# Down projection of a hybrid layer: four sums of activation blocks made by accumulating DMAs

## The diff under test

- When gate and up are multiplied, two of the four quarters of each tile pair are stored to DRAM with their signs turned (`turned`), except of the last pair.
- With the signs turned, each of T1 to T4 is a sum, up to its own sign. For the first group VectorE still makes them, with an addition. For the other four groups SyncE loads a base block into each sum's place (`load_bases`), and GpSimd issues a DMA that adds a second block to it: from DRAM for T1 and T3, from the place of T1 for T2 and of T2 for T4 (`add_block`). The 16 VectorE sums of these groups are gone.
- The issues of T1, T3 and T2 stand between GpSimd's low parts of a group's second weight piece, that of T4 ahead of the next piece. Each issue waits for the transfer that it builds on.
- Blocks with a turned sign (B11, T2, T3, B22) get it back in ScalarE's copy (scale -1) and in VectorE's low part (`scalar_tensor_tensor`, times -1, minus the high part). The order of the seven in a group is a little different (T3 ahead of T2, and T4's high part later).
- VectorE's low part of T2 waits until T4's accumulation is over, as it overwrites the block that is read.

```diff
+        def turned(c, q):
+            return c + 1 < N_GU and quarter(q)[1] == c % 2
...
+            def load_bases(g):
+                for j, h, t in ((T1, 0, 1), (T3, 0, 1), (T2, 1, 1), (T4, 1, 0)):
+                    r0 = (4 * g + 2 * h) * P
+                    sp.dma_start(down_raw(g, j), f_dram[r0:r0 + 2 * P, t * HALF:(t + 1) * HALF].rearrange(
+                        "(k p) t -> p k t", p=P)).then_inc(t_base, 16)
...
             load_f(1)
+            sp.wait_ge(prod_done, PB_DOWN)
+            load_bases(1)
             for g in range(GROUPS - 1):
                 for d in (2 * g + 2, 2 * g + 3):
                     sp.wait_ge(prod_done, duo_done(d - 2, 1, 6))
...
+                    elif g + 2 < GROUPS:
+                        load_bases(g + 2)
...
             def down_high(g, j):
                 if j in (T1, T2, T3, T4):
-                    act.wait_ge(down_t, 4 * g + {T1: 1, T2: 2, T3: 3, T4: 4}[j])
+                    if g:
+                        act.wait_ge(t_sum[j], 16 * g)
+                    else:
+                        act.wait_ge(down_t, {T1: 1, T2: 2, T3: 3, T4: 4}[j])
...
-                act.activation(down_hi(g, j), down_raw(g, j), ACT.Copy).then_inc(down_hi_ready, 1)
+                act.activation(down_hi(g, j), down_raw(g, j), ACT.Copy,
+                               scale=-1.0 if j in NEGATED else 1.0).then_inc(down_hi_ready, 1)
...
+            def add_block(g, j):
+                if j in (T1, T3):
+                    h = int(j == T3)
+                    r0 = (4 * g + 2 * h) * P
+                    pool.wait_ge(t_base, 64 * g)
+                    src = f_dram[r0:r0 + 2 * P, h * HALF:(h + 1) * HALF].rearrange("(k p) t -> p k t", p=P)
+                else:
+                    pool.wait_ge(t_sum[T1 if j == T2 else T2], 16 * g)
+                    src = down_raw(g, T1 if j == T2 else T2)
+                pool.dma_start(down_raw(g, j), src, accum_op=ALU.add).then_inc(t_sum[j], 16)
...
             def duo_low(d):
...
+                if d and d % 2 == 0:
+                    add_block(d // 2, T4)
...
                     pool.tensor_tensor(duo_low_at(d, i), raw, duo_hi(7 * d + i), ALU.subtract).then_inc(piece_lo, 1)
+                    if d % 2 and d + 1 < DUOS:
+                        for j in {1: (T1, T3), 4: (T2,)}.get(i, ()):
+                            add_block(d // 2 + 1, j)
...
             def down_lo(g, j):
...
                 if j in (T1, T2, T3, T4):
-                    dve.wait_ge(down_t, 4 * g + {T1: 2, T2: 4, T3: 3, T4: 4}[j])
-                tt_(down_low(g, j), down_raw(g, j), down_hi(g, j), SUB).then_inc(down_lo_ready, 1)
+                    if g:
+                        dve.wait_ge(t_sum[{T1: T2, T2: T4}.get(j, j)], 16 * g)
+                    else:
+                        dve.wait_ge(down_t, {T1: 2, T2: 4, T3: 3, T4: 4}[j])
+                if j in NEGATED:
+                    dve.scalar_tensor_tensor(down_low(g, j), down_raw(g, j), -1.0, down_hi(g, j), MUL, SUB
+                                             ).then_inc(down_lo_ready, 1)
+                else:
+                    tt_(down_low(g, j), down_raw(g, j), down_hi(g, j), SUB).then_inc(down_lo_ready, 1)
...
-                        last = (((down_lo, T1), (down_lo, T2), (down_lo, T3), (down_lo, T4)) if g == 0 else
-                                ((down_lo, T2), (down_lo, T3), (down_lo, T4), None))
+                        first = ((None, None, None, None), (None, None, (down_lo, B11), (down_lo, B21)),
+                                 ((down_lo, B22), (down_lo, T1), (down_lo, T3), None))
+                        other = (((down_lo, B11), None, None, None), ((down_lo, B21), (down_lo, B22), None, None),
+                                 ((down_lo, T1), (down_lo, T3), None, None))
+                        last = ((down_lo, T2), (down_lo, T4), None, None)
```

More of the change, by code:

```diff
@@ L69 @@
              + [(T4, k) for k in range(KH)])
-DOWN_LOWS = (B11, B21, B22, T1, T2, T3, T4)
+DOWN_LOWS = (B11, B21, B22, T1, T3, T2, T4)
+NEGATED = (B11, T2, T3, B22)
 FIRST_HIGHS = (B11, B21, T1, T2, T3, T4, B22)
@@ L431, in hybrid_layer @@
         down_t, down_hi_ready, down_lo_ready = sem("down_t"), sem("down_hi_ready"), sem("down_lo_ready")
+        t_base, t_sum = sem("t_base"), {j: sem(f"t_sum{j}") for j in (T1, T2, T3, T4)}
         last_in, t_hi_ready, t_lo_ready = sem("last_in"), sem("t_hi_ready"), sem("t_lo_ready")
@@ L637, in load_f @@
                 if g:
-                    sp.wait_ge(down_t, 4 * g)
+                    sp.wait_ge(down_t, 4)
                     sp.wait_ge(down_lo_ready, 7 * (g - 1) + (3 if g > 1 else 5))
@@ L704, in load_last_f @@
             def load_last_f():
-                sp.wait_ge(down_t, 4 * GROUPS)
                 sp.wait_ge(down_lo_ready, 7 * (GROUPS - 1) + 3)
@@ L1434, in _ @@
                     down_high(g + 1, B22)
+                if r == 3 and group:
+                    down_high(g + 1, T4)
                 if u and duo:
@@ L1440, in _ @@
                 if group:
-                    for j in ((B11,), (T1,), (T2, T3, T4), ())[r]:
+                    for j in ((B11,), (T1,), (T3, T2), ())[r]:
                         down_high(g + 1, j)
@@ L2121, in times @@
                 dve.wait_ge(f_scaled, 4 * c + q)
-                tt_(at_quarter(gs, q), at_quarter(gs, q), x, MUL).then_inc(f_ready, 1)
+                if turned(c, q):
+                    dve.scalar_tensor_tensor(at_quarter(gs, q), at_quarter(gs, q), -1.0, x, MUL, MUL).then_inc(f_ready, 1)
+                else:
+                    tt_(at_quarter(gs, q), at_quarter(gs, q), x, MUL).then_inc(f_ready, 1)
             def scale_up(c):
@@ L2153, in up_take, with down_sum @@
                 dve.wait_ge(f_scaled, 4 * c + C21)
-                tt_(b2(at_quarter(gs, C21)), couple(qb), b2(at_quarter(gs, C21)), MUL).then_inc(c_taken, 1)
-                dve.wait_ge(c_taken, 4 * p + C21)
[L2157 to L2165, removed]
+                out = b2(at_quarter(gs, C21))
+                if turned(c, C21):
+                    dve.scalar_tensor_tensor(out, couple(qb), -1.0, out, MUL, MUL).then_inc(c_taken, 1)
+                else:
+                    tt_(out, couple(qb), out, MUL).then_inc(c_taken, 1)
+                dve.wait_ge(c_taken, 4 * p + C21)
+            def down_sum(j):
+                dve.wait_ge(h_out, 16 * KD)
+                dve.wait_ge(f_in[0], 16)
                 if j != T1:
-                    dve.wait_ge(f_in[1], 16 * (g + 1))
+                    dve.wait_ge(f_in[1], 16)
                 if j in (T2, T4):
-                    dve.wait_ge(down_t, 4 * g + {T2: 1, T4: 2}[j])
-                if g == 0 and j == T4:
+                    dve.wait_ge(down_t, {T2: 1, T4: 2}[j])
+                if j == T4:
                     dve.wait_ge(down_lo_ready, 1)
-                a, b = {T1: (f_block(0, 1), f_block(0, 0)), T2: (f_block(1, 1), down_raw(g, T1)),
-                        T3: (f_block(1, 1), f_block(0, 1)), T4: (f_block(1, 0), down_raw(g, T2))}[j]
-                tt_(down_raw(g, j), a, b, SUB).then_inc(down_t, 1)
+                a, b = {T1: (f_block(0, 1), f_block(0, 0)), T2: (f_block(1, 1), down_raw(0, T1)),
+                        T3: (f_block(1, 1), f_block(0, 1)), T4: (f_block(1, 0), down_raw(0, T2))}[j]
+                tt_(down_raw(0, j), a, b, ADD).then_inc(down_t, 1)
             def down_lo(g, j):
@@ L2237, in _ @@
                 if c == 4:
-                    down_sum(0, T1)
-                    down_sum(0, T2)
+                    down_sum(T1)
+                    down_sum(T2)
                 if c == 5:
-                    down_sum(0, T3)
+                    down_sum(T3)
                     down_lo(0, B11)
                 if c == 6:
-                    down_sum(0, T4)
+                    down_sum(T4)
                     down_lo(0, T1)
```

## The program it belongs to

```python
n2 = rmsnorm(h, g_ffn[l])
h = h + (jax.nn.silu(n2 @ w_ffn_gate[l]) * (n2 @ w_ffn_up[l])) @ w_ffn_down[l]
...
y = rmsnorm(h, g_final)
```

## The kernel as it stood

| what | us |
|---|---|
| time, median of three (lowest to highest) | 1256.5 (1253.31 to 1257.98) |
| profiled execution, its time | 1256.12 |
| its span | 1254.3 |
| TensorE busy | 1222.4 (97%) |
| VectorE busy | 882.0 (70%) |
| GpSimd busy | 629.8 (50%) |
| ScalarE busy | 454.4 (36%) |

### One profiled run, no edit

One profiled execution on the slowest core, in us unless ns is written; L12 is line 12 of the kernel. 1 busy time (PEld: TensorE's weight loads), 2 busy tenths in 40 slices (PEclk: granted clock), 3 DMA queues, 4 the chain that ended last, 5 costly groups with the idle time before them and its releaser, 6 DMA issues.

```text
span 1254.3 us, 21565 instructions
## 1 busy us (share of the span) xinstructions
PE 1222.4 (97%) x8924; PEld 1211.9 (97%) x8924; DVE 882.0 (70%) x1058; ACT 454.4 (36%) x658; POOL 629.8 (50%) x380
## 2 busy tenths in 40 slices
PE   7999999999999999999999999999999899999997
PEld 7999999999999999999999999999999899999996
DVE  6795698828646545685765587775765899889645
ACT  5613311425222234543333343433343342334322
POOL 2322112121222122456666676666666988988824
PEclk9999999999999999989999999999999999999997
DMA  9269522155154454313223322132312732242203
GB/s 329 89 148 168 112 96 65 60 122 165 47 176 138 133 163 155 113 35 98 73 77 130 102 69 85 52 102 70 101 40 99 251 127 69 103 137 69 68 2 139
DMA packets 142987, 137.24 MB, mean 109 GB/s; under 512 B 10640, under 2 KB 123408, under 8 KB 142896
## 3 DMA queue, kind: packets, MB, share of 16 engines
q1 hardware_dynamic: 141744, 135.90, 35.7%
q10 hardware_dynamic: 1152, 0.06, 0.1%
HBM read 99.02 MB, written 33.65 MB: 106 GB/s over the span
## 4 chain that ended last, share of the span: by engine, by line
PE 82%; DVE 11%; issue 4%; ACT 1%; DMA 1%; POOL 1%; SPq 0%; DVEq 0%; POOLq 0%; ACTq 0%
PE psum L939 34%; PE psum L748 29%; PE psum L997 11%; PE psum L1014 2%; DVE acc L1582 2%; DVE S L1582 2%; DVE low_of L1582 1%; DVE raw_at L1582 1%; PE psum L768 1%; DVE sc_a L1582 1%; DVE sc_b L1582 1%; DMA xs<-in_x_turned 1%; PE psum L1030 1%; PE psum L860 1%; POOL w_lo L1481 1%
## 5 line engine op out<-in xcount | busy, mean ns | idle before, releaser
L1481 POOL TENSOR_TENSOR w_lo<-stage,w_hi 128x1024 fp32r<-128x1024 f32 (+1 forms) x44 | 106.5, 2422 | 385.3 <-ACT w_hi L1072 374.1
L939 PE MATMUL psum<-low_of,w_hi 128*128 128x264 f32 x1176 | 239.1, 285 | 0.0
L939 PEld LDWEIGHTS psum<-low_of,w_hi 128*128 128x128 f32 x1176 | 182.7, 188 | 0.0
L748 PE MATMUL psum<-x_hi,w_hi 128*128 128x352 f32 x720 | 155.0, 324 | 1.1 <-DVE UP L1582 0.5
L748 PE MATMUL psum<-x_hi,w_lo 128*128 128x352 f32 x720 | 154.2, 323 | 0.0
L748 PE MATMUL psum<-x_lo,w_hi 128*128 128x352 f32 x720 | 154.2, 323 | 0.0
L1582 DVE TENSOR_TENSOR acc<-psum,acc 128x528 f32<-128x528 f32 (+2 forms) x164 | 107.4, 674 | 46.1 <-PE psum L997 36.4
L939 PE MATMUL psum<-hi_a,w_hi 128*128 128x264 f32 x672 | 137.0, 285 | 0.0
L939 PE MATMUL psum<-hi_a,w_lo 128*128 128x264 f32 x672 | 135.8, 283 | 0.0
L748 PEld LDWEIGHTS psum<-x_hi,w_hi 128*128 128x128 f32 x720 | 121.5, 188 | 2.0 <-issue 1.0
L1501 POOL TENSOR_TENSOR w_lo<-pair_y,w_hi 128x512 fp32r<-128x512 f32 x55 | 86.8, 1577 | 72.6 <-ACT w_hi L1290 66.2
(11 more groups left out here) (342 smaller groups left out, 2638.2 us busy)
## 6 DMA issues: line engine op xcount, KB each, us to landing
f_scratch<-gs SPq DMA_DIRECT2D x44, 264.0 KB, 2.1
f_raw<-f_scratch SPq DMA_DIRECT2D x11, 1056.0 KB, 5.2
stage<-in_w_in SPq DMA_DIRECT2D x22, 512.0 KB, 4.8
pair_y<-in_w_ffn_gate SPq DMA_DIRECT2D x22, 512.0 KB, 5.1
stage<-in_w_ffn_up SPq DMA_DIRECT2D x22, 512.0 KB, 4.7
pair_y<-in_w_ffn_down SPq DMA_DIRECT2D x10, 512.0 KB, 4.2
stage<-in_w_ffn_down SPq DMA_DIRECT2D x10, 512.0 KB, 4.1
xs<-in_x_turned SPq DMA_DIRECT2D x8, 528.0 KB, 7.8
```

What stands on the lines that cost most here:

```text
L748: mm = pe.matmul(banks[:, b, 0:BLK], w[:, slot, col:col + P], x[:, k, b * BLK:(b + 1) * BLK], start=(i == 0 and step == 0), stop=(i == len ...
L939: mm = pe.matmul(out[:, b, :], w[:, slot, k * P:(k + 1) * P], x[:, b * HB:(b + 1) * HB], start=(first and k == 0 and step == 0), stop=(k = ...
L1481: pool.tensor_tensor(to[:, slot, 0:cols], stage[:, slot, 0:cols], hi[:, slot, 0:cols], ALU.subtract).then_inc(lo_ready, 1)
```

## Expected

TensorE bounds the kernel, in the down stage too, with gaps there. About 5 us of gaps closed against 3 us lost to the chain in each of four groups gives +7 us: 1263 us, range 1246 to 1284.

## On the chip

Change in run time: +5.8%.

The changed kernel takes 1329.0 us (median of four, 1323.97 to 1330.76) where the kernel before takes 1254.9 us in the same comparison. The ratio is 1.0583 (95% interval 1.0543 to 1.0624), some 74 us slower. The profiled execution's span is 1327.8 us, 73.5 us above that of before.

The account below looks back on a forecast made before the run.

Parts of the forecast that it names:

- TensorE has gaps of 8 us to give at most: Down stage: TensorE's waits, nearly all for VectorE's additions and low parts, are worth at most some 8 us, 0.7%.
- A chain of three transfers is the danger, and VectorE's order passes it on: T1, T2, T4, each issued after the one before lands, delay VectorE's low part of T2 and TensorE's additions.
- VectorE's low part of T2, which started at 1073.4, must now wait for that end, some 4 us: Second group: T2's low part waits some 4 us for T4's accumulation, ending near 1078, and holds back TensorE's additions.
- 3 us a group in the sum: Down stage: the transfer chain costs 3 us in each of four groups.
- the forecast's own times: Second group: T1 issued after 1053.4, T2 at about 1062, T4 at about 1070, T4 ending near 1078.
- 7 to 8 us: Landing time of each 528 KB accumulation, from loads of 5.2 to 7.8 us and the added read of its destination.
- GpSimd's own work come out even: GpSimd per group: about 4 us back from shorter low parts against four DMA issues at an estimated 1 us each.
- for some us in each group: GpSimd stands some us in each group behind T1 and T2, with little to spare; no cost in the sum.
- 10 us or more, each group loses 8 us: Slow case: accumulations take 10 us or more, each group loses 8 us, time near 1285 us.

Follow-up runs that it names:

- the best variant: The changed kernel with VectorE's low parts of T1 to T4 moved to the later part of a group's fourth output pair: 1283.3 us, ratio 1.0230.

## Review

### Why the prediction missed the size

The forecast was slower, 1263 us with 1284 at the upper end; it came out at 1329. The main cause: VectorE works its program in order, and in each of four groups it stands at the low part of T1, which overwrites T1's block, until the accumulation into T2 has read that block and landed (48.5 us in four waits, of 8.3 to 14.6 us). The PSUM additions stand behind it and TensorE behind them (58.7 us of waits for additions, 4.7 before), and TensorE then runs part of its matmuls at the lower clock. With nothing changed but the place of VectorE's low parts of T1 to T4, from the third and fourth output pair of a group to the later part of the fourth, the kernel took 1283.3 us, 46 of the 74 us back. Of the four low parts moved, only T1's had waited for a transfer.

- **TensorE has gaps of 8 us to give at most: right.** Its waits in the stage were 8.6 us before. VectorE's 40 us less of work could not pay more than that, and none of it was seen.
- **A chain of three transfers is the danger, and VectorE's order passes it on: right in kind.** With the signs turned and no accumulating transfer the kernel took 1253.8 us (ratio 0.9984), so the loss is the chain's and that of the order around it.
- **Wrong: the step "VectorE's low part of T2, which started at 1073.4, must now wait for that end, some 4 us" (3 us a group in the sum).** The forecast read the old place of T2's low part and the wait of T2 for T4. That wait never came in the changed kernel: T2's low part started with no idle time before it. The one that counts is T1's low part behind T2, which `down_lo` in the diff makes wait for T2's sum. In the group that the forecast timed (it says the second; by the rows it is the third) T1's low part started at 1069.0 in the kernel before, and by the forecast's own times T2 would land only at about 1070; the change had also moved T1's low part forward, to the start of a group's third output pair (its second slot in one group of four). T1 can't go out before the second pair has begun, since GpSimd's low part ahead of it needs a high part for which ScalarE waited 9.96 us for TensorE. In the third group of the changed kernel VectorE arrived 8.1 us after T1's issue (1083.5 less 1075.5), and T1 to T2's landing took 22.7 us: 14.6 us of standing. The forecast took the link of the chain that lies latest and not the one that is overwritten first.
- **Wrong in size: "7 to 8 us" for an accumulation.** One alone took 4.6 or 6.0 us, better than that. The pair in the middle took 12.4 and 11.8 us, as the two ran beside each other and beside two 1056 KB loads of the next blocks; issued earlier, ahead of these loads but still beside each other, they took 5.8 and 7.2 us in the third group. The Trainium skill, "DMA: Bandwidth & Descriptors", section "Issuing engines are not separate DMA queues", says that transfers run on the same 16 engines and interleave whoever issued them; the trace agrees: the median of such loads went from 5.2 to 10.5 us.
- **Left without a price: GpSimd's stands.** The forecast had GpSimd's own work come out even and let it stand "for some us in each group", at no cost. An issue itself took about 1 us (0.87 to 1.42), as estimated. But the issue of T3 stood 5 us behind that of T1 in every group, until about the time at which T1 landed (20.5 us in all), and that of T4 waited for T2 (27.3 us in all). The first of these also put off T2. It is not the main cause: TensorE waited only 4.1 us for GpSimd's low parts, and 8.7 us in the run with the late low parts, which had the same stands.
- **Left out of the sum: the clock.** TensorE's busy time grew by 13.0 us with the same matmuls. In the 10 us at whose middle the gap of 13 us ends the granted clock was 0.52, the level of 1.2 GHz; it was 1.00 ahead of the gap and again 10 us later. Waits and busy time together give 71.2 of the 73.5 us of span.
- **The upper end "10 us or more, each group loses 8 us"** was worked out for the wrong link too: the groups lost 7.0, 13.0, 11.6 and 10.5 us to T2, and about 14 us in all to B11's low part. The change had moved that one forward too, ahead of its high part, which ScalarE makes behind a weight load. This is a second, smaller cause, and the forecast had no term for it. The late low parts of T1 to T4 took both away, so the 46 us are not T2's alone. Moving B11's low part back as well brought nothing more (1284.0 us), as its wait was down to 1.1 us; what moving it alone would bring is open.

Issuing the accumulations earlier, with VectorE's order as in the change, also took the wait for T2 away (4.7 us left of 48.5), yet the kernel took 1312.3 us. Three VectorE low parts that last 1.25 us alone then took about 7 us each beside five of GpSimd's in a row, and TensorE waited 16.5 us behind them; B11's low part still cost it 14 us. So the place of VectorE's low parts is the larger lever of the two. What stays open is the remaining 25 us or so of the best variant: its waits (27.5 us, 8.6 before) are spread over GpSimd's low parts, the ends of groups and waits without a named releaser, and no run took them apart.

### What to carry to other kernels

When a computed value is replaced by a transfer, list every reader and every overwriter of the blocks on the way, and hold the landing against the first of them in program order, not against the last consumer; here the low part that overwrites the first link of the chain stood ahead of TensorE's additions. Size a chain of transfers by what runs beside it: the same 528 KB took 4.6 us alone and 11.8 us in company, from one SBUF block to another. Work taken from an engine that is 70% busy is worth no more than the waits for it, and an in-order engine that serves the critical one should get an operation with an uncertain wait behind its urgent work, not ahead.

### What the hardware showed that I had not expected

- Of two accumulating transfers issued by GpSimd one behind the other, the second was issued only 6.1 to 7.0 us after the first, about when the first landed (landing in 6.0 us, next issue at 6.35, in the third group), in all four groups and in every kernel with the accumulations. It is not that two can't be in flight: with the accumulations issued earlier, T2 went out 2.0 us after T3 in the third group without a stand, and T3 took 5.8 us to land. What the issue stands for the profile doesn't say, and it wasn't tried.
- A VectorE operation with two SBUF operands, 1.25 us alone, lasted 6.75 to 7.14 us beside five GpSimd operations in a row, and ended 1.12 us after the last of them. In the kernel before, operations of the two engines took turns: 2.36 us for VectorE beside one of GpSimd. The Trainium skill, "SBUF — State Buffer", section "SBUF: two separate sides", says that a VectorE instruction with two SBUF inputs contends with a GpSimd instruction that reads SBUF, and that the one that starts first holds the shared ports for the whole instruction. The turns of 2.36 us agree. If the long ones are the same contention, which no run tested, they go further: VectorE was passed over for five instructions, not one, when these stood ready behind a DMA issue; in a run of GpSimd's low parts without an issue ahead it took its turn (2.35 us).
- VectorE's low parts by the three-operand instruction that turns the sign take 1.25 us at the least, like the plain subtraction, and the turned signs cost the kernel nothing (0.9984).
